# A hybrid recurrence, convolution and mixture-of-experts layer: the order of the norm, the transposes and the routing ahead of the first expert

**Profiler page.** One profiled execution on the slowest core, in us unless ns is written; L12 is line 12 of the kernel. 1 busy time (PEld: TensorE's weight loads), 2 busy tenths in 40 slices (PEclk: granted clock), 3 DMA queues, 4 the chain that ended last, 5 costly groups with the idle time before them and its releaser, 6 DMA issues.

```text
span 1181.7 us, 13056 instructions
## 1 busy us (share of the span) xinstructions
PE 1075.3 (91%) x5548; PEld 436.7 (37%) x5548; DVE 302.3 (26%) x694; ACT 134.2 (11%) x203; POOL 2.9 (0%) x12
## 2 busy tenths in 40 slices
PE   5998897999999989898989898999999988989877
PEld 5885756343333332232323232323232323232222
DVE  1985522321312121212121212121212021211212
ACT  3011311021010101010101010101010000101001
POOL 0000000000000000000000000000000000000000
PEclk9998995999999999999999999999999999999999
DMA  9952452899999999999999999999999999999994
GB/s 333 331 179 73 149 182 83 284 408 394 409 406 409 403 409 405 411 410 408 407 409 408 409 409 409 409 409 409 409 409 409 409 409 408 409 409 409 409 410 184
DMA packets 116625, 426.94 MB, mean 361 GB/s; under 512 B 7664, under 2 KB 7828, under 8 KB 116532
## 3 DMA queue, kind: packets, MB, share of 16 engines
q1 hardware_dynamic: 114994, 424.03, 91.5%
q10 hardware_dynamic: 1570, 2.03, 0.5%
HBM read 424.99 MB, written 1.05 MB: 361 GB/s over the span
## 4 chain that ended last, share of the span: by engine, by line
PE 51%; DMA 46%; DVE 1%; ACT 1%; issue 1%; SPq 0%; DVEq 0%
DMA ring<-in_w 45%; PE ps L1218 28%; PE ps L974 5%; PE ps L1188 5%; PE ps L960 2%; PE ps L1261 2%; PE ps L1062 2%; PE ps L970 1%; DMA ring<-in_w_in 1%; PE ps L1235 1%; PE ps L1246 1%; PE ps L1017 1%; PE ps L1272 0%; PE ps L1196 0%; PE ps L1142 0%
## 5 line engine op out<-in xcount | busy, mean ns | idle before, releaser
L1218 PE MATMUL ps<-ring,xg 128*64 128x512 f32 x2112 | 504.9, 605 | 52.2 <-DMA ring<-in_w 51.0
L1218 PEld LDWEIGHTS ps<-ring,xg 128*64 128x64 f32 x2112 | 131.6, 136 | 382.3 <-DMA ring<-in_w 192.4
L1218 PE MATMUL ps<-ring,aT 128*64 128x512 f32 x960 | 225.5, 601 | 18.3 <-DMA ring<-in_w 17.4
L1218 PEld LDWEIGHTS ps<-ring,aT 128*64 128x64 f32 x960 | 61.2, 136 | 141.0 <-issue 85.5
L864 DVE TENSOR_TENSOR h<-h,ps 128x512 f32<-128x512 f32 x64 | 44.0, 688 | 247.5 <-PE ps L1261 247.5
L822 DVE TENSOR_TENSOR pre<-ps,b1T 128x256 f32<-128x256 f32 x64 | 24.2, 420 | 213.7 <-PE ps L1235 213.7
L1188 PEld LDWEIGHTS ps<-sel,n 128*128 128x128 f32 x512 | 62.8, 200 | 27.7 <-issue 25.4
L1261 PE MATMUL ps<-y,gsel 128*128 128x512 f32 x128 | 71.2, 642 | 0.7 <-ACT y L539 0.7
L841 DVE TENSOR_TENSOR gs<-glu,sig 128x512 f32<-128x512 f32 x32 | 20.8, 688 | 198.9 <-ACT sig L498 198.8
L1188 PE MATMUL ps<-sel,n 128*128 128x128 f32 x512 | 69.1, 291 | 2.7 <-DVE selg L812 1.9
L974 PE MATMUL ps<-nT,ring 128*128 128x256 f32 x256 | 58.1, 387 | 0.0
(11 more groups left out here) (196 smaller groups left out, 440.5 us busy)
## 6 DMA issues: line engine op xcount, KB each, us to landing
ring<-in_w SPq DMA_DIRECT2D x384, 1024.0 KB, 18.6
ring<-in_w_in SPq DMA_DIRECT2D x14, 1024.0 KB, 15.4
ring<-in_w_out SPq DMA_DIRECT2D x4, 1024.0 KB, 8.4
h<-in_x SPq DMA_DIRECT2D x2, 512.0 KB, 6.1
wrow<-in_norm_w ACTq DMA_DIRECT2D x1, 512.0 KB, 5.5
wrow<-in_final_w ACTq DMA_DIRECT2D x1, 512.0 KB, 3.7
out<-h SPq DMA_DIRECT2D x1, 512.0 KB, 2.7
out<-h SPq DMA_DIRECT2D x2, 256.0 KB, 2.5
```

Of the source, the lines that this page charges most:

```text
L1218: last = mm(ps[at, 2 * g + b, :], x[:, c, at], ring[:, slot, k * D + b * CW:k * D + (b + 1) * CW], start=(c == 0), stop=(c == C - 1))
```

**Starting point.**

| | before |
|---|---|
| median of 3 runs | 1184.85 us (1182.41 to 1187.93) |
| the profiled execution's own time | 1183.34 us |
| its span in the profile | 1181.7 us |
| busy: TensorE, VectorE, ScalarE | 1075.3, 302.3, 134.2 us |
| moved by DMA | 426.94 MB, mean 361 GB/s |
| chain that ended last | TensorE 51%, DMA 46%; of this DMA into the ring from the expert weights 45% |

**Reference program.**

```python
n    = rmsnorm(x, norm1_w)
qz, fz_f, fz_b, iv, gz, cv, cg = split(n @ w_in)           # seven projections, 512 columns each
a    = hgrn2_mixer(qz, fz_f, fz_b, iv, gz, ...)             # recurrence in both directions
b    = conformer_conv(cv, cg, ...)                          # GLU, 31 taps, LayerNorm, swish
h    = x + concat(a, b) @ w_out
n2   = rmsnorm(h, norm2_w)                                  # h / rms(h) * norm2_w
logits = n2 @ router_w + router_b
top_val, top_idx = top_k(logits, 4)
gates  = softmax(top_val)
# for each expert e and the tokens that chose it:
hdn  = n2[tokens] @ w1[e] + b1[e]                           # 1024 -> 2048
act  = min(glu, 7) * sigmoid(1.702 * min(glu, 7)) * (clip(lin, -7, 7) + 1)
h[tokens] += gate * (act @ w2[e] + b2[e])                   # 1024 -> 1024
y    = rmsnorm(h, final_norm_w)
```

**Modification.**

- The second norm: the rows of `h` are transposed before they are normed, in halves, as soon as the output projection's half is added. The weight `norm2_w` is multiplied into the router's weights (`rw`), and the row's scale and the router's bias are applied to the logits afterwards on VectorE. The normed rows `n2`, which the gathers read, are still made, for rows 0 beside the projection and for rows 1 while TensorE computes the ranks.
- Halves of the output projection, of the transposes and of the logits alternate on TensorE.
- `choose` writes all of `sel` first and signals, then `selg`; for the first pair the gates themselves are computed between the two. The second gather of the first pair has a PSUM bank of its own (6), the first unit waits for the first half of the gathered rows only, and the transposes of the gates come between units of the first pair.
- The first norm is taken row block by row block, and so are its transposes.
- The loads of `norm2_w`, the router's weights and its bias are issued later. A dummy Exp is put on ScalarE ahead of the logits.
- In the recurrence, two blocks of a projection are put between `products(0)` and `products(1)`, and `across()` comes between the two halves of the last part of the last projection; ScalarE copies its result before it takes the sigmoid of that projection.

The diff, without the declarations and semaphore names:

```diff
@@ -130,6 +130,10 @@
         ones_v = sb("ones_v", [P, P])
         ones_c = sb("ones_c", [P, P])
         ssum = sb("ssum", [P, 8])
+        rt = sb("rt", [P, 8, NT, E])
+        sm = sb("sm", [P, 8, NT])
+        mx = sb("mx", [P, NT, 8])
+        lg = sb("lg", [P, NT, E])
         ident = cst[:, K_ID:K_ID + P]
...
         n1w = prmT[:, 32:32 + C]
+        n2w = prmT[:, 40:40 + C]
         rw = sb("rw", [P, C, E], stack=front)
-        rb = sb("rb", [1, E], stack=front)
+        rb = sb("rb", [P, E], stack=front)
         lbs = sb("lbs", [P, 6, 2, H], stack=front)
         orms = sb("orms", [P, 16], stack=front)
-        lg = sb("lg", [P, NT, E], stack=front)
-        mx = sb("mx", [P, NT, 8], stack=front)
-        sm = sb("sm", [P, 8, NT], stack=front)
         flat = "p h t -> p (h t)"
...
+        def gather_bank(n, hf):
+
+            return 6 if isinstance(n, int) and n == 0 and hf == 1 else 7
 
         def filled(pos):
@@ -355,10 +360,6 @@
         @block.scalar
         def _(act):
             a = nc.scalar
-            act.dma_start(wrow[:], norm2_w.partition_broadcast(P)).then_inc(w2r_in, 16)
-            act.dma_start(rw[:], router_w.rearrange("(c p) e -> p c e", p=P)).then_inc(r_in, 16)
-            act.dma_start(rb[:], router_b.rearrange("(a e) -> a e", a=1)).then_inc(r_in, 16)
-
             step = [0]
 
             def link(ins):
@@ -371,11 +372,12 @@
             a.activation(ssum[:, 6:7], eps[:], ACT.Sqrt)
             for t in range(NT):
                 act.wait_ge(x_in[t], 16)
-                last = a.activation(junk[:, t, :], h[:, t, :], ACT.Square,
-                                    accum_out=ssum[:, t:t + 1])
-            link(last)
-            a.activation(ssum[:, 2:4], ssum[:, 0:2], ACT.Sqrt, bias=eps[:], scale=1.0 / D).then_inc(rms1, 1)
+                link(a.activation(junk[:, t, :], h[:, t, :], ACT.Square, accum_out=ssum[:, t:t + 1]))
+                a.activation(ssum[:, 2 + t:3 + t], ssum[:, t:t + 1], ACT.Sqrt, bias=eps[:], scale=1.0 / D)\
+                 .then_inc(rms1, 1)
             act.dma_start(msk_f, masks).then_inc(m_in, 16)
+            act.dma_start(rw[:], router_w.rearrange("(c p) e -> p c e", p=P)).then_inc(r_in, 16)
+            act.dma_start(rb[:], router_b.partition_broadcast(P)).then_inc(r_in, 16)
 
             act.wait_ge(prm_sb, 2)
             for c in range(C // 2):
@@ -384,6 +386,7 @@
                  .then_inc(nT_act, 1)
             act.wait_ge(xT_ok, C // 2)
             act.dma_start(b1_rows, b1).then_inc(b1_in, 16)
+            act.dma_start(wrow[:], norm2_w.partition_broadcast(P)).then_inc(w2r_in, 16)
 
             act.wait_ge(sc_ok, 1)
             a.activation(lbs[:, 2:4], lbs[:, 0:2], ACT.Exp).then_inc(sc_ok, 1)
@@ -436,12 +439,12 @@
                 rows_b = slice(b * SUB, (b + 1) * SUB)
                 last = a.activation(am[rows_b, :, :, rows_b].rearrange("p h i j -> p (h i) j"), ad[rows_b], ACT.Copy)
             last.then_inc(am_ok, 1)
+            act.wait_ge(prod, N_GROW + 2)
+            a.activation(off[:].rearrange("p d h t -> p (d h t)"), pair(3), ACT.Copy).then_inc(off_ok, 1)
             act.wait_ge(proj, GZ + 1)
             act.wait_ge(ev_dve, 1)
             a.activation(sA, heads(pair(GZ % 2)), ACT.Sigmoid).then_inc(ev_act, 1)
             a.activation(ssum[:, 6:7], eps[:], ACT.Sqrt)
-            act.wait_ge(prod, N_GROW + 2)
-            a.activation(off[:].rearrange("p d h t -> p (d h t)"), pair(3), ACT.Copy).then_inc(off_ok, 1)
 
             act.wait_ge(av, 1)
             a.activation(acc[:], heads(pair(3)), ACT.Square).then_inc(o2_ok, 1)
@@ -449,28 +452,22 @@
             a.activation(orms[:, 0:8], ps[:, 0, 0:8], ACT.Sqrt, bias=eps[:]).then_inc(ostd_ok, 1)
             act.wait_ge(obc_ps, 1)
             a.activation(q[:], heads(pair(0)), ACT.Copy).then_inc(obc_ok, 1)
-            def n2_to_columns(t):
-                act.wait_ge(n2T_ps, t + 1)
+            for t in range(NT):
+                act.wait_ge(hT_ps, 2 * t + 1)
                 a.activation(nT[:, 0:4, t * P:(t + 1) * P], ps[:, 6 * t, :].rearrange("p (c t) -> p c t", c=4), ACT.Copy)\
-                 .then_inc(n2T_sb, 1)
-
-
-            for t in range(NT):
-                act.wait_ge(h_ok, t + 1)
+                 .then_inc(hT_act, 1)
+                act.wait_ge(h_ok, 2 * t + 2)
                 link(a.activation(junk2[t], h[:, t, :], ACT.Square, accum_out=ssum[:, t:t + 1]))
                 a.activation(ssum[:, 2 + t:3 + t], ssum[:, t:t + 1], ACT.Sqrt, bias=eps[:], scale=1.0 / D)\
                  .then_inc(rms2, 1)
-                if t == 0:
-                    n2_to_columns(0)
             act.dma_start(b2_rows, b2).then_inc(b2_in, 16)
-            n2_to_columns(1)
-            act.dma_start(wrow[:], final_w.partition_broadcast(P)).then_inc(fw_in, 16)
-
+            a.activation(ssum[:, 6:7], eps[:], ACT.Exp)
             act.wait_ge(lg_ok, 1)
-            act.wait_ge(lgt_ps, NT)
             for t in range(NT):
                 last = a.activation(rt[:, 0, t, :], lg[:, t, :], ACT.Exp, bias=sm[:, 0, t:t + 1])
             last.then_inc(ex4_ok, 1)
+            act.wait_ge(n2_ok, NT)
+            act.dma_start(wrow[:], final_w.partition_broadcast(P)).then_inc(fw_in, 16)
 
             def evacuate_glu(n):
                 act.wait_ge(s_mm, done(n, GLU, C - 1))
@@ -501,7 +498,8 @@
                 act.wait_ge(s_xps, 2 * n + hf + 1)
                 if isinstance(n, int) and n >= 2:
                     act.wait_ge(s_mm, done(n - 2, LIN, C - 1))
-                a.activation(xg[:, buf, 4 * hf:4 * hf + 4], ps[:, 7, :].rearrange("p (c s) -> p c s", c=4), ACT.Copy)\
+                src = ps[:, gather_bank(n, hf), :].rearrange("p (c s) -> p c s", c=4)
+                a.activation(xg[:, buf, 4 * hf:4 * hf + 4], src, ACT.Copy)\
                  .then_inc(s_x, 1)
 
             def gates_copy(n, buf):
@@ -511,10 +509,10 @@
                 a.activation(gsel[:, buf], ps[:, 7, 0:NT * P].rearrange("p (i t) -> p i t", i=NT), ACT.Copy)\
                  .then_inc(s_gt, 1)
 
+            for hf in (0, 1):
+                x_copy(0, 0, hf)
             act.wait_ge(gT_ps, 1)
             a.activation(gT, ps[0:E, 4, 0:T], ACT.Copy).then_inc(gT_sb, 1)
-            for hf in (0, 1):
-                x_copy(0, 0, hf)
             gates_copy(0, 0)
             for n in range(PAIRS):
                 if n > 0:
@@ -570,9 +568,9 @@
                 ins.then_inc(dve_seq, 1)
                 dve.wait_ge(dve_seq, step[0])
 
-            dve.wait_ge(rms1, 1)
-            link(w.reciprocal(ssum[:, 4:6], ssum[:, 2:4]))
             for t in range(NT):
+                dve.wait_ge(rms1, t + 1)
+                link(w.reciprocal(ssum[:, 4 + t:5 + t], ssum[:, 2 + t:3 + t]))
                 w.tensor_scalar(n2[:, t, :], h[:, t, :], ssum[:, 4 + t:5 + t], None, ALU.mult).then_inc(xn_ok, 1)
 
             dve.wait_ge(prm_ps, 1)
@@ -668,6 +666,10 @@
                                   msk[:, BASE:BASE + 1, :].to_broadcast([P, H * NT, P]),
                                   pair(2).rearrange("p (a t) -> p a t", t=P)).then_inc(lev, 1)
 
+            dve.wait_ge(r_in, 32)
+            for c in range(C):
+                last = w.tensor_scalar(rw[:, c, :], rw[:, c, :], n2w[:, c:c + 1], None, ALU.mult)
+            last.then_inc(rw_ok, 1)
             dve.wait_ge(fills, 6)
             conv_input(0)
             conv_input(1)
@@ -722,32 +724,43 @@
                                               in1=gate[:, hd, :], op0=ALU.mult, op1=ALU.mult)
             last.then_inc(cata_ok, 1)
 
-            dve.wait_ge(w2r_in, 16)
-
-            def n2_to_columns(t):
-                dve.wait_ge(n2T_ps, t + 1)
+            def add_rows(t, half):
+                dve.wait_ge(oproj, 2 * t + half + 1)
+                cols = slice(half * CW, (half + 1) * CW)
+                w.tensor_tensor(h[:, t, cols], h[:, t, cols], ps[:, (4, 2)[half] + t, :], ALU.add).then_inc(h_ok, 1)
+
+            def rows_to_columns(t):
+                dve.wait_ge(hT_ps, 2 * t + 2)
                 w.tensor_copy(nT[:, 4:8, t * P:(t + 1) * P], ps[:, 6 * t + 1, :].rearrange("p (c t) -> p c t", c=4))\
-                 .then_inc(n2T_dve, 1)
-
-            for t in range(NT):
-                for half in range(2):
-                    dve.wait_ge(oproj, 2 * t + half + 1)
-                    cols = slice(half * CW, (half + 1) * CW)
-                    last = w.tensor_tensor(h[:, t, cols], h[:, t, cols], ps[:, (4, 2)[half] + t, :], ALU.add)
-                    if t == 1 and half == 0:
-                        n2_to_columns(0)
-                last.then_inc(h_ok, 1)
+                 .then_inc(hT_dve, 1)
+
+            def row_scale(t):
                 dve.wait_ge(rms2, t + 1)
                 link(w.reciprocal(ssum[:, 4 + t:5 + t], ssum[:, 2 + t:3 + t]))
+
+            def normed_rows(t):
                 w.scalar_tensor_tensor(out=n2[:, t, :], in0=h[:, t, :], scalar=ssum[:, 4 + t:5 + t], in1=wrow[:],
```

(207 more changed lines are left out.)

**Outcome.** Change in run time: -1.5%.

| | before | after |
|---|---|---|
| median | 1186.38 us (4 runs, 1182.41 to 1187.93) | 1168.18 us (4 runs, 1163.91 to 1170.22) |
| span of the profiled execution | 1181.7 us | 1165.5 us |
| busy: TensorE, VectorE, ScalarE | 1075.3, 302.3, 134.2 us | 1066.5, 303.2, 134.5 us |

The ratio of after to before is 0.9847, 95% interval 0.9807 to 0.9887: the change makes the kernel 1.5% faster, 1.1% to 1.9%. In a second comparison the same two kernels gave 0.9862 (0.9826 to 0.9898).

A forecast was written before the change was run, and what follows sets the result against it. From 260 to 1150 us the weight stream was taken to bound the kernel, DMA fully busy at 408 GB/s. Routing 8.8 plus front 6.0 gave 14.8 us, 1184.85 - 14.8 = 1170 us, range 1164 to 1176.

The forecast's parts named there:

- The stream sets the end, and the first expert unit sets the stream: Whole kernel: the end should move by what the start of the first expert unit, 207.25 us, moves.
- The routing: Second norm's transposes through logits, ranks and gathers to the first unit: shorter by about 8.8 us together.
- To the logits on VectorE: Routing: transposes ahead of the norm and interleaved halves let TensorE's second logits end 4.5 us earlier.
- From there to the first gather: Routing: one VectorE operation less, counts and gates behind the ranks, sel ahead of selg give 2 us.
- From the first gather to the end of the first unit: Routing: second gather's 0.78 us wait, gates' transpose (0.66 us) and last copy off the path give 2.3 us.
- The front: First projection, recurrence's issue gap and `across` with its copy: 6 us together.
- The first projection: Front: 0.6 MB of other loads issued later and a pipelined first norm remove its 1.90 us weight wait: 1.9 us.
- The gap of 3.31 us at the recurrence's products: Front: a projection piece now separates the products around this issue gap; 1.5 us counted, unsure whether it just moves.
- Taking the products across halves, and their copy: Front: `across` and its copy earlier remove a 1.85 us wait and some tail before the attention product: 2.6 us.
- Gates and bias sums moved between units: Early expert units: gates' transposes and bias sums between them lose nothing, as TensorE's units outpace the stream's there.
- The way to the other side: First pair's eight units at half clock, 3.3 us each instead of 1.9, front's gains vanish: about 1187 us; slower 0.02.

**Why the prediction was right in its time, and short on the routing.**

The prediction said 1170 us, with 1164 to 1176; measured were 1168.18 us, 18.2 us less than before by the medians (16.7 less than the 1184.85 from which the prediction started) and 16.2 us by the profiled spans. The first expert unit ended 17.9 us earlier: in the pair of traces before and after, the shorter routing brought 13.3 us of this, of which 6.0 are the shorter chain and 7.3 are TensorE's clock, and the part ahead of it 4.6 us.

**The stream sets the end, and the first expert unit sets the stream: right.** The prediction said that the end moves by what the start of the first unit moves. The change moved that start by 16.5 us (207.25 to 190.73) and the span by 16.2 us. Over eight traces of seven kernels, the end of the first unit lay between 189.2 and 210.6 us, and what came after it took 971.1 to 974.5 us. The exchange is nearly one for one, not quite: between the two extremes the unit's end moved by 21.4 us and the span by 18.0. From 260 us on DMA moves 407 to 409 GB/s, before and after; the Trainium skill, "DMA: Bandwidth & Descriptors", section "Where 436 GB/s comes from", has 435 GB/s as the ceiling of the ports and reports 425 measured, and the trace's 409 agrees with a stream that runs near it. The same section lets about 358 GB/s, a core's share of its memory, bind for loads from HBM; the 409 measured here, with one core running, are above that, and the measurement decides. All of the change's gain lies in the first 193 us.

**The routing, forecast to shrink by 8.8 us: too little, it shrank by 13.3 us.** The routing is the transposes, the router's product, the top four, the ranks and the two gathers. From the last uninterrupted block of output projections to the end of the first unit it took 53.2 us before, 39.9 and 38.9 us in two traces after. In three parts, each before minus after:

- To the logits on VectorE, 32.9 to 27.9 us: 5.0 us, forecast 4.5.
- From there to the first gather, 7.2 to 4.6 us: 2.6 us, forecast 2.
- From the first gather to the end of the first unit, 13.0 to 7.3 us: 5.7 us, forecast 2.3. By these traces this is the term that was mis-sized.

The step that failed is the treatment of the clock. The prediction subtracted steps from a chain whose remaining steps it took to keep their lengths, and named the clock only as a danger. But before, TensorE ran at 1.2 GHz, the lower of its two levels, from 183 to 210 us, pauses of 0.7 to 2.6 us each followed by work at half clock, and what it did there took up to twice as long. Two gathers took 3.78 and 3.75 us before and the unit behind them 3.35; after, 5.46 us for both and 1.94.

That this is the clock and not the new order is shown by leaving the order alone: the kernel before with nine idle matmuls in TensorE's waits kept full clock through the routing, the routing took 44.2 us instead of 53.2, and the kernel ran 4.3 to 8.5 us faster (ratio 0.9946, 0.9928 to 0.9964). The change with its waits filled in the same way took 38.2 us. So at a held clock the shorter chain is worth 44.2 - 38.2 = 6.0 us, and the clock the rest: (53.2 - 44.2) - (39.9 - 38.2) = 7.3 us. The idle matmuls stick out of the waits a little, so this split is good to about 1 us, and in a kernel before whose clock happens to come back earlier the clock's part is smaller: with the front alone changed, the unchanged routing took 49.4 us, which makes it 3.5 us. All executions together put it in between. By mean clock and span, idle matmuls alone brought the time at half clock from about 31 to 13 us of an execution, and the change brought it from 34 to 18 us. At 5.0 us gained for 18 us less of half clock, the change's 16 us less are worth some 4 us (an estimate). The new order alone, with the waits filled on both sides, is worth 0.9873 / 0.9946, some 0.7% or 9 us, about 6 of it in the routing and the rest ahead of it.

With the clock held on both sides the three parts of the routing shrank by 2.3, 1.6 and 2.2 us, where 4.5, 2 and 2.3 were forecast. So the last two were sized about rightly as steps, and what the last one brought beyond them is clock. The first was forecast at twice what it is worth as a step, since it was read from pieces that ran at half clock, and that it came out at 5.0 us is luck.

**The front, forecast at 6.0 us: too much.** It ends 4.6 us earlier in the first trace and 2.7 us in the second; over six traces with the new front it ended between 151.0 and 154.7 us, over two with the old one at 157.4 and 158.4 us, 4.8 us apart in the mean. The kernel before with this part alone had a ratio of 0.9938 (0.9910 to 0.9967). Its terms:

- The first projection did start 2.4 us earlier (16.79 to 14.35; forecast 1.9), but the earlier start was followed by half clock from 15.2 to 18.6 us, over the first projection. The first norm, the transposes and the projections end only 0.8 us earlier. That the earlier start brings this half clock is not shown: the first projection took 27.9 us in the trace before and 29.4 to 30.8 in the six traces with the new front, but also 29.3 in the kernel before with idle matmuls added, which starts it at 17.05 us.
- The gap of 3.31 us at the recurrence's products stays. Two projection blocks between the first two products were forecast to save 1.5 us; the gap is 2.77 us after, and 2.5 to 3.0 us in the other traces with the new order. The prediction read it as standing between two products. It stands inside the second, after 74 to 84 recorded matmuls of its 128, and is put down to no engine, so work put ahead of that product did not fill it.
- Taking the products across halves, and their copy, ahead of the last half projection brought 1.8 us (forecast 2.6): in the chain of waits the attention product starts 4.4 us earlier where what lies ahead of it was 2.6 us earlier.
- The rest of the front's gain is clock again: a block of eight projection matmuls behind the gap took 6.36 us before and 4.93 after, 6.30 in the second trace after, and 3.63 in the changed kernel with idle matmuls further on, whose front is the same and had full clock there. This part comes and goes.

**Gates and bias sums moved between units cost nothing: roughly right.** What follows the first unit took 971.1 us before and 972.8 and 973.6 us after, 1.7 to 2.5 us more. By the unit's start, which the prediction used, it is 0.3 to 1.0 us more, since the slower first unit of before is then counted in. Nor is it the moved work: with only the front changed, and with this part of the change put back, 972.7 and 972.3 us followed the unit.

Forecast were 8.8 + 6.0 = 14.8 us; the traces show 13.3 + 4.6 = 17.9 us to the end of the first unit, less 1.7 us behind it. The routing was forecast 4.5 us short and the front 1.4 us over; that these errors had opposite signs, and that the 1.7 us came off, brought the sum closer than the routing, and this is luck.

**The way to the other side did not come.** The fear was that TensorE would keep half clock through the first pair's eight units. In all six traces with the change or a part of it the clock was full again at the latest 1 us into the first unit.

**What to carry to other kernels.**

Where a stream through a full ring sets the end, find the event that first frees a slot: here the end moved with it nearly one for one. In a chain of short handovers, look at the granted clock before adding up lengths: here the work between the pauses ran at half clock, so a length read there is not what the step is worth at full clock, and idle matmuls in the waits tell how much of the chain is clock (here 9 of 53 us). And do not read the clock's part from one trace, as it differs between executions.

**What the runs showed of the hardware that was not expected.**

- The same program loses and regains the clock at other places from one execution to the next. In two executions of the changed kernel the granted clock was at half from 185.9 to 189.3 us, and from 181.9 to 185.3 us. The unchanged routing of the kernel before kept half clock to 210 us in one execution, and in the variant with the new front to 197 us. The Trainium skill, "TensorE: Matmul & The Clock Gate", section "What's actually happening", says that how many matmuls a kernel runs at the low clock at its start differs from run to run. These traces show the like in the middle of a kernel, and here it moved the routing of one and the same order of work by 3.8 us (53.2 and 49.4).
- At a held clock the changed kernel's spread did not shrink visibly: 1165.35 to 1169.48 us with the clock held, 1166.32 to 1168.89 without.
- The gaps that are put down to no engine stand in the same place of the program in all eight traces, 2.5 to 3.4 us inside the second of the recurrence's products. A change of what stands around them did not move them. Their cause was not tested and stays open.
